# A window of 1,024 positions in parts of 512, 256 and 256 in place of two of 512

## The diff under test

`HALVES` parts of 512 positions become `PARTS` = 3 parts of 512, 256 and 256. Every operation of a part works on the columns `SPAN[p]`; chunks 0 to 3 run between the FFN units of part 1, chunks 4 and 5 between those of part 2, and chunks 6 and 7 with the projections. The units of FFN, k, v, beta and decay are planned once for each part, so their weights are streamed and split three times; the RMS norms, the l2 norms and the conv halo are done for each part, with semaphore counts to match.

```diff
+SPAN = (slice(0, HALF), slice(0, HALF // 2), slice(HALF // 2, HALF))
+PARTS = len(SPAN)
+PART_CHUNKS = (range(0, 4), range(4, 6), range(6, 8))
...
-CHUNK_WEIGHTS = (1.3, 1, 1, 0.8)
+CHUNK_WEIGHTS = (1, 0.8)
...
-    for p in range(HALVES):
+    for p in range(PARTS):
         f, t0 = [], 0
...
-        names += [("v", h) for h in range(HEADS if p == 0 else HEADS - LATE)]
+        names += [("v", h) for h in range(HEADS if p < PARTS - 1 else HEADS - LATE)]
...
-    fill = spread_over([(u, 0) for u in ffn[1]], range(NCH), {}, [1] * NCH)
-    fill.update(spread_over(mid[:-KEPT], range(NCH, 2 * NCH), SLOW, CHUNK_WEIGHTS))
+    fill = {}
+    for p in range(1, PARTS):
+        chunks = PART_CHUNKS[p - 1]
+        fill.update(spread_over([(u, 0) for u in ffn[p]], chunks, {}, [1] * len(chunks)))
+    fill.update(spread_over(mid[:-KEPT], PART_CHUNKS[-1], SLOW, CHUNK_WEIGHTS))
...
-                    TT(gate_s[:, :], a[:, :], rstd[0][:, :], mult).then_inc(ff["gate"], 1)
+                    TT(gate_s[:, w], a[:, w], rstd[0][:, w], mult).then_inc(ff["gate"], 1)
...
+                    e, end = row - HEADS, slice(at.stop - TAPS + 1, at.stop)
+                    if u.p < PARTS - 1:
+                        TT(halo[u.p][:, e, 0:TAPS - 1], a[:, end], rstd[1][:, end], mult).then_inc(cv["halo"], 1)
                     if u.p:
-                        dve.wait_ge(pad, 2 + row - HEADS + 1)
-                        TT(src[:, 0:TAPS - 1], kept, ones[:, 0:TAPS - 1], mult).then_inc(pad, 1)
-                    else:
-                        TT(kept, a[:, n - TAPS + 1:n], rstd[1][:, n - TAPS + 1:n], mult).then_inc(pad, 1)
-                    TT(src[:, TAPS - 1:TAPS - 1 + n], a[:, :], rstd[1][:, :], mult).then_inc(cv["in"], 1)
+                        dve.wait_ge(cv["halo"], 2 * HEADS * (u.p - 1) + e + 1)
+                        TT(src[:, 0:TAPS - 1], halo[u.p - 1][:, e, 0:TAPS - 1], ones[:, 0:TAPS - 1], mult).then_inc(cv["pads"], 1)
+                    TT(src[:, TAPS - 1:TAPS - 1 + n], a[:, at], rstd[1][:, at], mult).then_inc(cv["in"], 1)
...
-                part = slice(HALF // 2 if u.kind == "q" else 0, HALF)
+                part = SPAN[u.p]
...
-            ffn_piece(ffn[1][0])
-            for c in range(NCH):
-                for s in STAGES:
-                    stage(c, s)
-                    for u, _s in fill[c, s]:
-                        if u is not ffn[1][0]:
-                            ffn_piece(u)
-            kv_pieces(1)
+            for p in range(1, PARTS):
+                ffn_piece(ffn[p][0])
+                for c in PART_CHUNKS[p - 1]:
+                    for s in STAGES:
+                        stage(c, s)
+                        for u, _s in fill[c, s]:
+                            if u is not ffn[p][0]:
+                                ffn_piece(u)
+                kv_pieces(p)
             mid_piece(*mid[0])
-            for c in range(NCH, 2 * NCH):
+            for c in PART_CHUNKS[-1]:
```

More of the change, by code:

```diff
@@ L110, in bare @@
         out += [(plan.unit(kind, 0, b), None) for b in range(NB)]
-    mid += [(plan.unit("v", 1, hd, 0, [DT]), 0) for hd in range(HEADS - LATE, HEADS)]
+    mid += [(plan.unit("v", PARTS - 1, hd, 0, [DT]), 0) for hd in range(HEADS - LATE, HEADS)]
     bare(mid, "hT")
-    mid += [(plan.unit("q", 1, hd, 0, [DT]), 0) for hd in range(HEADS)]
+    mid += [(plan.unit("q", PARTS - 1, hd, 0, [DT]), 0) for hd in range(HEADS)]
     blocks(mid, "gv", NB)
@@ L235, in build @@
         dn_w = new("dn_w", [P, P])
-        halo = new("halo", [P, 2 * HEADS, 4])
+        halo = [new(f"halo{p}", [P, 2 * HEADS, 4]) for p in range(PARTS - 1)]
         col = [new(f"col{n}", [P, 8]) for n in range(6)]
@@ L292, in build @@
         ff = {n: sem(f"ffn_{n}") for n in ("gate", "silu", "up", "prod", "hi", "ready", "down")}
-        cv = {n: sem(f"conv_{n}") for n in ("in", "step", "done", "silu")}
+        cv = {n: sem(f"conv_{n}") for n in ("in", "step", "done", "silu", "halo", "pads")}
         l2 = {n: sem(f"l2_{n}") for n in ("sq", "sum", "ln", "inv", "used")}
@@ L316, in build, with in_aux @@
         PROJ = ("gv", "gu", "go", "ga", "gb")
+        def in_aux(i):
+            return (0, 1, None, 2, 3)[i]
         def ffi(u):
@@ L324, in build @@
         late = {u for u, _s in mid if u in conv_index}
-        Q_SILU = conv_index[U["q", 1, 0, 0]]
+        Q_SILU = conv_index[U["q", PARTS - 1, 0, 0]]
         def bank_read(u):
@@ L346, in bank_read, with chunks_of, small, part_of @@
                     "wo": tl["h2"], "gu2": tl["hid"], "dn2": tl["h3"]}[k], u.i + 1
-        L2_Q = 2 * HEADS
+        L2_Q = PARTS * HEADS
+        NORM_SPAN = (SPAN[0], SPAN[0], SPAN[0], SPAN[1], SPAN[2])
+        NORM_RSTD = (0, 1, 0, 1, 1)
+        MIX_NORM = (1, 3, 4)
+        def chunks_of(cols):
+            return slice(cols.start // C, cols.stop // C)
+        def small(t, p):
+            at = chunks_of(SPAN[p])
+            return t[:, at.start * HEADS:at.stop * HEADS]
+        def part_of(c):
+            return [c in r for r in PART_CHUNKS].index(True)
+        def opens(c):
+            return c == PART_CHUNKS[part_of(c)][0]
         def dv(c, g):
@@ L538, in square @@
                     act.wait_ge(nm["added"], DT * i + k)
-                A(sq[:, :], h[:, k, :], ACT.Square).then_inc(nm["sq"], 1)
+                w = NORM_SPAN[i]
+                A(sq[:, w], h[:, k, w], ACT.Square).then_inc(nm["sq"], 1)
             def root(i, source, ready=None):
-                act.wait_ge(*(ready or (nm["sums"], (i + 1) // 2 + 1)))
-                A(col[i][:, 0:NCH], source[:, 0:NCH], ACT.Sqrt, bias=consts[:, 0:1], scale=1.0 / D).then_inc(nm["root"], 1)
+                act.wait_ge(*(ready or (nm["sums"], in_aux(i) + 1)))
+                n = chunks_of(NORM_SPAN[i])
+                A(col[i][:, n], source[:, n], ACT.Sqrt, bias=consts[:, 0:1], scale=1.0 / D).then_inc(nm["root"], 1)
             def broadcast(i, source, ready=None):
-                act.wait_ge(*(ready or (nm["bc"], (i + 1) // 2 + 1)))
-                A(rstd[i % 2][:, :], source[:, :], ACT.Copy).then_inc(nm["rstd"], 1)
+                act.wait_ge(*(ready or (nm["bc"], in_aux(i) + 1)))
+                w = NORM_SPAN[i]
+                A(rstd[NORM_RSTD[i]][:, w], source[:, w], ACT.Copy).then_inc(nm["rstd"], 1)
             def ffn_piece(u):
@@ L552, in ffn_piece @@
                     act.wait_ge(ff["gate"], ffi(u) + 1)
-                    A(gate_s[:, :], gate_s[:, :], ACT.Silu).then_inc(ff["silu"], 1)
+                    A(gate_s[:, SPAN[u.p]], gate_s[:, SPAN[u.p]], ACT.Silu).then_inc(ff["silu"], 1)
                 elif u.kind == "up":
                     act.wait_ge(ff["prod"], ffi(u) + 1)
-                    A(hh[:, u.i - sum(FF_GROUPS[:u.g]), :], up_s[:, :], ACT.Copy).then_inc(ff["hi"], 1)
+                    A(hh[:, u.i - sum(FF_GROUPS[:u.g]), SPAN[u.p]], up_s[:, SPAN[u.p]], ACT.Copy).then_inc(ff["hi"], 1)
                 elif u.g == len(FF_GROUPS) - 1:
-                    i = 2 * u.p + 1
+                    i = MIX_NORM[u.p]
                     act.wait_ge(ff["down"], dni(u) + 1)
-                    A(xh[:, u.i, :], h[:, u.i, :], ACT.Copy, scale=vecs[:, V_NM + u.i:V_NM + u.i + 1]).then_inc(nm["hi"], 1)
+                    A(xh[:, u.i, SPAN[u.p]], h[:, u.i, SPAN[u.p]], ACT.Copy, scale=vecs[:, V_NM + u.i:V_NM + u.i + 1])\
+                        .then_inc(nm["hi"], 1)
                     square(i, u.i)
@@ L565, in l2_inverse @@
                     act.wait_ge(l2["sum"], e + 1)
-                    A(aux[j % HG][:, :], aux[j % HG][:, :], ACT.Ln, bias=consts[:, 2:3]).then_inc(l2["ln"], 1)
+                    t = aux[j % HG][:, SPAN[e // HEADS]]
+                    A(t, t, ACT.Ln, bias=consts[:, 2:3]).then_inc(l2["ln"], 1)
                 for e, j in batch:
                     act.wait_ge(l2["ln"], e + 1)
-                    A(aux[j % HG][:, :], aux[j % HG][:, :], ACT.Exp, scale=-0.5).then_inc(l2["inv"], 1)
+                    t = aux[j % HG][:, SPAN[e // HEADS]]
+                    A(t, t, ACT.Exp, scale=-0.5).then_inc(l2["inv"], 1)
             def l2_square(e, t, w):
@@ L592, in kv_pieces @@
                     if at == ("k", 1):
-                        root(2 * p + 1, aux[0])
+                        root(MIX_NORM[p], aux[0])
                     if u.kind == "ab":
-                        broadcast(2 * p + 1, aux[0])
+                        broadcast(MIX_NORM[p], aux[0])
                     if u.kind == "xs":
@@ L601, in kv_pieces @@
                         act.wait_ge(ab["gv"], 2 * p + 2)
[L602 to L605, removed]
+                        n = small(eg, p).shape[-1]
+                        A(small(eg, p), a[:, 0:n], ACT.Exp).then_inc(ab["gact"], 1)
+                        A(small(gl, p), a[:, n:2 * n], ACT.Exp).then_inc(ab["gact"], 1)
+                        A(small(kd, p), small(kd, p), ACT.Exp).then_inc(ab["gact"], 1)
+                    if at == ("v", 2 - last_part):
                         for hd in (HG + 2, HG + 3):
```

(99 more changed lines are left out.)

67 lines of the change are left out of this document (36 added, 31 removed).

## The computation

```python
n = rmsnorm(h + 0.5 * swiglu_ffn(rmsnorm(h), ffn1))            # 1024 positions, D = 1024, FF = 2816
q, k, v, g_out, beta, decay, u, vg, gate_a, gate_b = split(n @ w_in)
q, k, v = silu(causal_depthwise_conv(cat(q, k, v)))           # 4 taps
o = gated_delta_rule_chunked(l2norm(q), l2norm(k), v, beta, log_alpha)   # state runs over all positions, 8 heads
y_a = (rmsnorm(o) * silu(g_out)) @ dn_w_o
y_b = spatial_gating(gelu(u), gelu(vg)) @ gm_w_o
h = h + (sigmoid(gate_a) * y_a + sigmoid(gate_b) * y_b) @ w_out
h = h + 0.5 * swiglu_ffn(rmsnorm(h), ffn2);  out = rmsnorm(h)
```

## Baseline

| what | value |
|---|---|
| time, median of 3 runs | 1492.85 us |
| time of the profiled execution, beside its span | 1497.13 us, 1495.0 us |
| spans of the eight cores | 1473.0 to 1495.0 us |
| TensorE / VectorE / ScalarE / GpSimd busy | 92% / 54% / 44% / 16% of the span |
| chain that ended last | TensorE 81%, VectorE 8%, ScalarE 6% |
| DMA | 167.76 MB, mean 112 GB/s |
| high half of a weight tile (ScalarE, line 530) | 308 of 1045 ns |
| low half (VectorE, line 813; GpSimd, line 503) | 218 of 1201 ns; 90 of 2370 ns |

### One profiled run, no edit

The page is one execution under the profiler, slowest core; times in us unless marked ns, Lnnn a source line. Parts: engine busy times, 40 slices in busy tenths (PEclk is TensorE's granted clock), DMA queues, the critical chain, the costliest instruction groups (busy, mean ns, idle before and its releaser), DMA issues.

```text
span 1495.0 us, 25771 instructions; the slowest of 8 cores (1473.0 to 1495.0 us)
## 1 busy us (share of the span) xinstructions
PE 1382.1 (92%) x10938; PEld 1126.3 (75%) x10938; DVE 800.7 (54%) x1269; ACT 652.6 (44%) x982; POOL 240.9 (16%) x134
## 2 busy tenths in 40 slices
PE   4999999999999899999999999999779868987997
PEld 3888888888787777887887887777668556765786
DVE  4443444345676843444453355568735263417897
ACT  5232232123476524314422422546434655555786
POOL 1000000000573000000000000134123574640000
PEclk9999999999999999999999999999979787988999
DMA  4433333332522232232222221222113343439896
GB/s 140 115 97 96 99 99 99 99 91 79 162 71 85 73 84 71 71 85 72 71 86 72 72 77 54 83 77 85 57 46 126 114 156 112 144 115 301 288 328 236
DMA packets 47345, 167.76 MB, mean 112 GB/s; under 512 B 5280, under 2 KB 5424, under 8 KB 47232
## 3 DMA queue, kind: packets, MB, share of 16 engines
q1 hardware_dynamic: 45648, 161.04, 35.3%
q0 software_dynamic: 1296, 4.56, 1.1%
q10 hardware_dynamic: 288, 0.52, 0.1%
HBM read 165.58 MB, written 0.52 MB: 111 GB/s over the span
## 4 chain that ended last, share of the span: by engine, by line
PE 81%; DVE 8%; ACT 6%; issue 2%; DMA 1%; POOL 1%; POOLq 0%; SPq 0%; DVEq 0%; ACTq 0%
PE acc L1249 21%; PE acc L1250 20%; PE acc L1251 20%; PE acc L1269 4%; PE acc L1271 3%; PE acc L1270 3%; ACT w_hi L530 2%; PE aux L1406 2%; DVE dn_TTc L1007 1%; DVE w_lo L813 1%; PE aux L1396 1%; PE aux L1448 1%; ACT dn_TT L650 1%; PE aux L1356 1%; PE aux L1299 1%
## 5 line engine op out<-in xcount | busy, mean ns | idle before, releaser
L530 ACT ACTIVATE w_hi<-w_raw 128x1024 fp32r<-128x1024 f32 (+2 forms) x308 | 320.2, 1045 | 655.5 <-PE acc L1251 569.1
L1249 PE MATMUL acc<-xh,w_hi 128*128 128x512 f32 (+2 forms) x1040 | 415.9, 400 | 25.6 <-DVE w_lo L813 13.1
L1250 PE MATMUL acc<-xl,w_hi 128*128 128x512 f32 (+2 forms) x1040 | 404.1, 389 | 0.0
L1251 PE MATMUL acc<-xh,w_lo 128*128 128x512 f32 (+2 forms) x1040 | 403.8, 388 | 0.0
L503 POOL TENSOR_TENSOR w_lo<-w_raw,w_hi 128x1024 fp32r<-128x1024 f32 (+1 forms) x90 | 212.6, 2370 | 1102.9 <-ACT w_hi L530 1102.6
L813 DVE TENSOR_TENSOR w_lo<-w_raw,w_hi 128x1024 fp32r<-128x1024 f32 (+1 forms) x218 | 259.0, 1201 | 67.7 <-ACT w_hi L530 66.5
L1249 PEld LDWEIGHTS acc<-xh,w_hi 128*128 128x128 f32 (+1 forms) x1040 | 198.9, 191 | 72.3 <-issue 19.1
L1250 PEld LDWEIGHTS acc<-xl,w_hi 128*128 128x128 f32 (+1 forms) x1040 | 199.0, 191 | 40.1 <-issue 2.8
L1251 PEld LDWEIGHTS acc<-xh,w_lo 128*128 128x128 f32 (+1 forms) x1040 | 198.6, 191 | 40.6
L1249 PE MATMUL acc<-hh,w_hi 128*128 128x512 f32 x352 | 140.8, 400 | 0.0
L1250 PE MATMUL acc<-hl,w_hi 128*128 128x512 f32 x352 | 138.6, 394 | 0.0
(11 more groups left out here) (287 smaller groups left out, 1696.8 us busy)
## 6 DMA issues: line engine op xcount, KB each, us to landing
w_raw<-in_w_gate SPq DMA_DIRECT2D x44, 512.0 KB, 3.9
w_raw<-in_w_up SPq DMA_DIRECT2D x44, 512.0 KB, 3.9
w_raw<-in_w_gu SPq DMA_DIRECT2D x44, 512.0 KB, 8.3
w_raw<-in_w_mix SPq DMA_DIRECT2D x40, 512.0 KB, 3.8
w_raw<-in_w_down SPq DMA_DIRECT2D x32, 512.0 KB, 4.1
w_raw<-in_w_dn SPq DMA_DIRECT2D x22, 512.0 KB, 12.3
w_raw<-in_w_k SPq DMA_DIRECT2D x16, 512.0 KB, 3.9
w_raw<-in_w_v SPq DMA_DIRECT2D x16, 512.0 KB, 3.8
```

The source lines that it names most:

```text
L530: A(his[b][:, 0:w], raws[r][:, 0:w], ACT.Copy).then_inc(w_hi_done, 1)
L1249: MM(o, hi[:, k, :], a[:, k, part], start=(k == 0), stop=False)
L1250: MM(o, hi[:, k, :], z_[:, k, part], start=False, stop=False)
L1251: last = MM(o, lo[:, k, :], a[:, k, part], start=False, stop=(k == kt - 1))
```

## Timing with the edit

New time over old: 1.0484, so slower.

The change makes the kernel slower: the ratio to the kernel before is 1.0484, 95% interval 1.0446 to 1.0521. The two runs of the changed kernel in which no die ran at a lowered clock took 1565.08 and 1566.41 us (the median of all four, with two disturbed ones, is 1580.64; before, 1494.38). The profiled execution took 1566.41 us, its slowest core 1564.6, against 1495.0 before: +70.

A forecast was written before the change was run, and what follows sets the result against it. The prediction took TensorE's own order of work to set the pace in all three stages before the change. FFN +115, k, v +30 and projections -85 summed to +60, about 1,552 us, between 1,508 and 1,590.

The forecast's parts named there:

- a move that saves little: Moving a chunk from the projections to the FFN: nearly neutral, 40 us a chunk against 35; the second narrow part a cost.
- A 256-column matmul costs more than half of a 512-column one: FFN matmuls of positions 512 to 1023: 1,584 of 0.225 us are 356 us, afterwards 3,168 of 0.120 are 380.
- FFN +115: First FFN of positions 512 to 1023: 495 us becomes 610, from 380 of matmuls, 210 for six chunks, some 20 of stalls.
- 20 of stalls: FFN: some 20 us, as one unit of 2.9 us, not 5.4, stands beside each chunk step, whose VectorE work stays.
- the chunk of 35 us: Price of a chunk beside the FFN: (495 - 356) / 4 = 35 us, so six chunks 210.
- k, v +30: k, v projections after the FFN: 95 us becomes some 125, from 31 units of about 3.7 us and two starts.
- Projections -85: Projections with the last chunks: 270 us becomes 185, with narrower late v units and two chunks at 36 to 40 us.
- The strongest other side: Chunks cost only 27 us of busy time, projections at full clock: FFN +47, k, v +25, projections -110; faster had chance 0.12.

## Review

### Why the prediction was right

The main cause of the slowdown is that working the second 512 positions as two narrow parts costs more than the moved chunks bring. With the three parts kept and the two chunks put back beside the projections the kernel is 5.6% slower than before, 84 us: in its trace the FFN is 53 us longer, the k, v stages are 40 longer, and the projections 7 shorter, with narrower late v units. Moving the chunks takes the 5.6% to 4.8%, some 12 us. The forecast of 1,552 us, 60 above before, named this balance, with a move that saves little (40 us a chunk against 35): +72 was measured by the ratio (0.0484 of 1,494), inside the range. The terms behind it were further off than the sum, which is in part luck.

The forecast's stages were cut at round times (480, 1070 and 1340 us). The trace has the first delta-rule matmul at 503.4, that of chunk 4 at 1063.7 and the tail at 1358.5, so between these events the FFN before took 470.6 us and not 495, k, v 89.7 and not 95, and the projections 294.8 and not 270. This shifted the price of a chunk in both places.

*A 256-column matmul costs more than half of a 512-column one.* Forecast from 0.120 against 0.225 us: +24 us in the FFN. This held: with only the matmuls cut to 256 columns in the kernel before, the FFN stage took 19.7 us more, the k, v stage 2.8, and the whole kernel 34 (13 of them in the projections, where almost nothing was cut; that part is not explained).

*FFN +115.* Measured +102. The forecast added 24 for the matmuls, 70 for two more chunks at 35 each, and 20 of stalls because half as long a fill stands beside each chunk step. By the same reckoning the trace has 24, 57 and 20. The 57 are the second narrow FFN's 247.4 us less its 190 of matmuls, 29 for each of two chunks; the 20 are in the first narrow FFN, whose four chunks cost (325 - 190) / 4 = 34 us each where four cost (470.6 - 356) / 4 = 29 before. So the stalls came as forecast, and the mis-sized term is the chunk of 35 us, which held a share of the 23 us before 503.4. That half the fill is why the first narrow part loses 20 us is read from the trace, and no run tested it: a chunk step has 3.0 us of matmuls beside it there, 5.6 before and 5.9 in the second narrow part, TensorE's waits in that stage doubled from 13 to 26 us, and its busy time beyond the FFN's own matmuls rose by 7 (299 - 190 against 458 - 356). Without the two chunks the second narrow FFN took 199 us, so they cost 48 of the 57 us, 24 each at the margin.

What a wait does to the clock shows at a place in the first narrow FFN (start us, length us, and what TensorE waited for; then the windows of two units, with the granted clock third from the right):

```profile
561.67 1.08 PE L1490 MATMUL aux<-dn_Tf,dn_NT 64*64 64x64 f32 x8 [2.74 <-ACT dn_V L696]
562.69 0.58 PE L1300 MATMUL acc<-xh,w_hi 128*128 128x256 f32 x1
563.07 0.41 PE L1301 MATMUL acc<-xl,w_hi 128*128 128x256 f32 x1
563.28 0.41 PE L1302 MATMUL acc<-xh,w_lo 128*128 128x256 f32 x1
...
570.09 0.28 PE L1301 MATMUL acc<-xl,w_hi 128*128 128x256 f32 x1
570.21 0.28 PE L1302 MATMUL acc<-xh,w_lo 128*128 128x256 f32 x1
```

```profile
562.69:568.00 5.31, 5.31 (x25) 5.19 (x24) 2.43 (x3) 0.92 (x3) 0.00 (x0) 0.50 0.35 99
569.30:572.00 2.70, 2.70 (x23) 2.70 (x24) 1.56 (x2) 0.96 (x4) 0.00 (x0) 1.00 0.11 12
```

Behind a wait of 2.74 us for a chunk's step the 24 matmuls of the next unit start 0.21 us apart at a granted clock of 0.50, the lower of the clock's two levels (1.2 GHz), and the unit takes 5.3 us, not 2.9; the unit behind it is back at 0.12 and 1.00 (2.4 GHz). In this place the wait thus costs about as much again; over the stage the busy time rose by 7 us where the waits rose by 13. The Trainium skill ("TensorE: Matmul & The Clock Gate", section "HAM oscillation — how this bites in real kernels") tells of the same pattern, matmuls that start at the lower clock behind each wait; this case's trace agrees, with a granted clock of 0.94 in a stage that stood at 0.99 with half the waits.

*k, v +30.* Measured +39.5 (89.7 to 129.2). The forecast had VectorE set the pace with 3.7 us a unit, 125 us in all. The time came out 4 us from that, but the step behind it does not hold as it stands: with two of the four conv passes left out, 17 and 14 us less of VectorE's work, the two narrow stages lost only 8.9 and 3.9 us, and with the weights of the last part split at an eighth of the width the second lost 9.3. In the trace the stage is a chain through VectorE's passes, ScalarE's table loads and logarithms and then the next weight's halves, and the forecast priced only the first of them. That its total is near is luck.

*Projections -85.* Measured -69 on the slowest core, -62 as a mean over the eight. The mis-sized step is the price of a chunk beside the projections: (270 - 112) / 4 = 40 us spread all of the stage's waits and its clock of 0.84 over the chunks. Taking two away brought 61.5 us, 31 each (59 as a mean over the eight cores); the other 7 had gone with the chunks still there and the late v units narrower. The clock of the stage hardly changed (0.87 before and 0.88 after, as a mean over the eight cores), and TensorE's waits for low halves of weights grew from 5 to 21 us. Giving half of those low halves from GpSimd to VectorE left the stage at 222 us against 226, so GpSimd's pace is not the reason; which step makes them late stays open.

Against the forecast the FFN came out 13 us better, k, v 10 and the projections 16 worse, and the stages that it left alone 3 better: together 10 worse.

*The strongest other side* was that moved chunks cost only their busy time and the projections run at full clock: 1,455 us. In the second narrow part that is what the two chunks cost: 48 us, where TensorE's busy time rose by 47. But the first narrow part lost 20 us with its own four, the narrow k, v stages took 40 us more and not 25, and the clock in the projections stayed low, so they gave 69 us and not 110.

The third pass over the weights, 44 MB and 85 weight tiles more, had no term of its own in the forecast. With it cut to an eighth of the width the kernel took 3.4% over before, not 4.8: it costs about 20 us, 8 of them in the FFN, where TensorE is busy for 97% of the time, and 9 in the k, v stage behind it.

### What to carry to other kernels

Before work is moved under a busier stage, cut the stages at events of the program, not at round times, and price the piece at its margin in both places (what the stage loses when one piece goes), not as the stage's remainder divided by the count: here the margins were 31 us beside the projections and 24 in the narrow FFN, where the remainders, cut at the events, were (294.8 - 112) / 4 = 46 and 29. When the move needs a finer split, count for each unit what does not shrink with its width: weight splits, table loads, halo copies and fixed matmul time; a unit that halves on the bounding engine lets the others come up beside it. The chunk's chain of steps cost 34 us a chunk beside 3.0 us of matmuls a step, and 29 beside 5.6 (356 us over 64 steps).

### What the runs showed of the hardware

A copy of 128 x 3 elements between two SBUF tiles on VectorE took 0.15 us, and up to 2.3 us when GpSimd was in a split of its own; it then ended with GpSimd's instruction. An operation of 8 x 256 and one such copy on VectorE, then GpSimd's splits beside them, in the changed kernel (start us, length us, engine, line; x2 are two splits in a row):

```profile
852.25 2.51 DVE L1018 TENSOR_TENSOR ab_y<-ab_y,ab_t 8x256 f32<-8x256 f32 x1
...
864.48 2.34 DVE L953 TENSOR_TENSOR conv_in<-halo,ones 128x3 f32<-128x3 f32 x1
```

```profile
852.14 2.34 POOL L532 TENSOR_TENSOR w_lo<-w_raw,w_hi 128x1024 fp32r<-128x1024 f32 x1 [5.95 <-ACT w_hi L559]
...
864.42 4.71 POOL L532 TENSOR_TENSOR w_lo<-w_raw,w_hi 128x1024 fp32r<-128x1024 f32 x2 [0.62 <-ACT w_hi L559]
```

The Trainium skill ("Trainium Architecture — The Big Picture", section "What this means for kernel authors") says that VectorE and GpSimd share a port pair under an exclusive lock. The trace agrees for the operations above, which have all tensors in SBUF; the conv passes, which have a tensor in a PSUM bank, kept their 0.49 us beside GpSimd. In the first narrow k, v stage the halo copies took 10.6 us in 16 pieces (659 ns each on average).

A 256-column matmul was issued every 0.120 us against 0.225 for 512 columns. The Trainium skill ("TensorE: Matmul & The Clock Gate", section "Back-to-back issue gap") gives 262 and 518 cycles for the isolated gap of one matmul, an estimate of 0.109 and 0.216 us at 2.4 GHz, and about 131 ns at 512 columns for a stream of weight loads and matmuls. The trace here is such a stream, and its rows lie 0.011 and 0.009 us above the isolated gap, so the measured figures decide.
